# Later w_out loads in the second FFN, split first x tiles, and the last two LayerNorms spread over three engines

## The chip, the cores and the metric

One Trainium2 chip, 8 cores. Each core runs the same program on its own batch element (a 2048 x 1024 activation); no data passes between cores during the run. The metric is the device time of the slowest core in microseconds, the median of several runs. The kernel before takes 1278.68 us (three runs, 1277.39 to 1280.91).

## What is computed

One decoder layer, post-norm, on x of shape (8, 2048, 1024):

```python
h = LN1(ALPHA * x + 0.5 * swiglu(x, w_ffn1_in, w_ffn1_out))      # FFN of width 2816
h = LN2(ALPHA * h + parallel_mixer(h))                            # HGRN2 scan heads + causal pooling
h = LN3(ALPHA * h + memory_attention(h, mem))                     # 4 heads into 256 memory tokens
h = LN4(ALPHA * h + 0.5 * swiglu(h, w_ffn2_in, w_ffn2_out))
# swiglu(h) = (silu(h @ w_gate) * (h @ w_up)) @ w_out ;  LN(z) = (z - mean) * rsqrt(var + eps) * g + b
```

## The kernel before, in words

**Tiling.** The tokens of a core are 16 tiles of 128. The whole work is 64 tile numbers `g`: 0 to 15 the first FFN, 16 to 31 the mixer, 32 to 47 the attention, 48 to 63 the second FFN. Each `g` ends in a residual sum and a LayerNorm in one of four f32 buffers `zt[0..3]`. For `g` below 48 the result is stored to the DRAM tensor `resid`, cast to bf16 (`nb`, two buffers; L804 on VectorE, L812 on GpSimd for the attention's tiles) and turned into the next stage's transposed operand by a DMA transpose from SyncE's queue (L822). For the last 16 tiles the result goes to `out`.

**Order.** There is no scheduler at run time. Every piece of work is a Python generator that yields a planned time before each piece; `weave` merges the generators of one engine by these times, and that is the order of the engine's in-order queue. A yielded number therefore sets only the order, semaphores set when a piece may run. All DMAs that cast f32 to bf16 (every weight load) are issued from GpSimd (POOL), in order with its arithmetic. Loads and stores of `zt`, the transposes L822 of LayerNorm results and the transposes L2196 of the attention's probabilities are issued from SyncE (SP).

**Attention into second FFN.** The second FFN's first half (1024 tokens, `f=1, half=0`) has 44 steps, each a "gate" and an "up" product of 8 matmuls of 512 columns. Steps 0 to 3 need tokens 0 to 511 and stand among the attention's products; step 4, the fifth, at planned time `F2`, needs the transposed LayerNorm results of tiles 36 to 39 (`xt_done`). The weights come through four buffers `wi` (`ffn_wi_pool`, L1440). The output weights, `wo`, are 22 slices `j` of 128 x 1024, 512 KB of f32 in DRAM and 256 KB as bf16 in SBUF, loaded by `ffn_wo_pool` (L1452); they are first read by the sums `t_sums_dve` (L1241), in four chunks, long after step 4. In `F2 + 7.2 * j - 28.0`, slices 0 to 3 stand before `F2`.

**Start.** x tiles 0 to 3 come in f32 into `zt` by plain DMAs: 0 and 2 from SP, 1 and 3 from ACT (ScalarE's queue), 2 waiting for 0 and 3 for 1. They are cast on VectorE (L845), transposed on TensorE (L581), copied (L877). The first matmuls (L916) need tiles 0 and 1 and the first weight slice.

**End.** The second FFN's output is made by a seven-product scheme on pairs of token tiles: per pair the products `P1, V1, R1, V2, R2, P2, V3` (L1324, 11 matmuls each, the last `V3` in two column halves). For the last pair, `n == 7`, `za` is tile 59's buffer (`zt[2]`, place 62 in the order `SEQ`) and `zb` tile 63's (`zt[3]`, place 63). The residual sums are VectorE's (L1374 for `R2`, L1378 and L1380 for `P2`, L1392 for `V3`) and GpSimd's (L1405 for `z_b1`, L1409 for `z_a0`). Each LayerNorm is `bn_stats` (L729, L722, L1394), `bn_aggr` (L735), on GpSimd a variance plus eps (L753) and a power of -0.5 (L755), then on VectorE centring times gain (L794, or L787 by halves for the last tile) and scaling plus shift (L799, or L790 by halves).

Of the kernel before, what the change touches and what calls it, by code (L numbers as in the profile page):

```python
# [310 lines left out]
def build():  # L311
# [28 lines left out]
    with st:  # L340
# [311 lines left out]
        def x_first_sp(e):  # L652
            for tt in (0, 2):
                yield -100.0 + 1.5 * tt
                if tt:
                    e.wait_ge(sem("x_first0"), 16)
                e.dma_start(out=zt[tt], in_=x_d[tt * 128:(tt + 1) * 128, :]).then_inc(sem(f"x_first{tt}"), 16)

        def x_first_act(e):
            for tt in (1, 3):  # L660
                yield -101.5 + 1.5 * tt
                if tt == 3:
                    e.wait_ge(sem("x_first1"), 16)
                e.dma_start(out=zt[tt], in_=x_d[tt * 128:(tt + 1) * 128, :]).then_inc(sem(f"x_first{tt}"), 16)

        def ln_store_sp(e):
            for n, g in enumerate(SEQ):
                yield ln_at(g, "store")
                rows = slice((g % 16) * 128, (g % 16) * 128 + 128)
                if n == 63:  # L670
                    for c in range(2):
                        e.wait_ge(sem("ln_out"), n + 1 + c)
                        e.dma_start(out=out_d[rows, 512 * c:512 * c + 512], in_=zt[n % 4][:, 512 * c:512 * c + 512]).then_inc(
                            sem(f"z_store{n % 4}"), 16)
                    continue
                e.wait_ge(sem("ln_out"), n + 1)
                e.dma_start(out=(out_d if g >= 48 else res_d)[rows, :], in_=zt[n % 4]).then_inc(sem(f"z_store{n % 4}"), 16)
# [97 lines left out]

        def ln_norm_dve(e):
            for n, g in enumerate(SEQ):
# [3 lines left out]
                g_by, s_by, name = norm_of(g)  # L781
                yield ln_at(g, "cen")
                e.wait_ge(sem("ln_rstd"), n + 1)
                if n == 63:
                    for c in range(2):
# [3 lines left out]
                        e.wait_ge(sem("ln_cen"), n + 1 + c)  # L789
# [50 lines left out]
        def x_cast_dve(e):  # L840

            for tt in range(4):
                yield t_x(tt) - 0.5 - tt % 2
                e.wait_ge(sem(f"x_first{tt}"), 16)
# [484 lines left out]
        def pair_copy_act(e):  # L1329
            for half in range(2):  # L1330
                for p in range(4):
# [9 lines left out]
                    e.activation(sg[0], ps(key), AF.Identity).then_inc(free(key), 1)  # L1341

        def pair_res_dve(e):
            for half in range(2):
                for p in range(4):
# [28 lines left out]
                    e.scalar_tensor_tensor(za[:, 0:512], za[:, 0:512], ALPHA, ps(k), ALU.mult, ALU.add).then_inc(free(k), 1)  # L1374
                    k = ("P2", half, p)
                    yield t_prod(half, p, "P2") + PR + 0.1
                    e.wait_ge(full(k), after(k))
                    e.scalar_tensor_tensor(zb[:, 0:512], zb[:, 0:512], ALPHA, ps(k), ALU.mult, ALU.add)  # L1378
                    e.wait_ge(sem("z_b1"), n + 1)
                    e.tensor_tensor(zb[:, 512:1024], zb[:, 512:1024], ps(k), ALU.subtract).then_inc(free(k), 1)  # L1380
# [7 lines left out]
                    e.wait_ge(free(("P2", half, p)), after(("P2", half, p)))  # L1388
# [7 lines left out]
        def pair_res_pool(e):  # L1396
            for half in range(2):
                for p in range(4):
# [6 lines left out]
                    e.tensor_tensor(zb[:, 512:1024], zb[:, 512:1024], sg[1], ALU.add).then_inc(sem("z_b1"), 1)  # L1405
                    k = ("R2", half, p)
# [813 lines left out]
        def _(e):  # L2220
            weave(x_first_act(e), const_act(e), s_u4_act(e), s_seed_act(e), s_gate_late_act(e), s_u2_act(e), s_gate_act(e), x_xt_act(e), ffn_silu_act(e, 0), prep_act(e),
                  mix_proj_act(e), mix_log_act(e), mix_exp_act(e), mix_decay_act(e), mix_osq_act(e), mix_on_act(e), mix_pool_act(e),
                  att_exp_act(e), att_norm_act(e), att_et_act(e), ffn_silu_act(e, 1), pair_copy_act(e), ln_sums_act(e))
# [9 lines left out]
        def _(e):  # L2233
            weave(ln_gain_pool(e), const_pool(e), x_load_pool(e), ffn_wi_pool(e, 0), ffn_wo_pool(e, 0), ln_stat_pool(e), ln_nb_pool(e), prep_load_pool(e),
                  mix_load_pool(e), att_load_pool(e), mix_decay_pool(e), mix_sb_pool(e), mix_orstd_pool(e),
                  ffn_wi_pool(e, 1), ffn_wo_pool(e, 1), pair_res_pool(e))

        @block.sync
        def _(e):
            weave(x_first_sp(e), const_sp(e), ln_load_sp(e), ln_store_sp(e), ln_tr_sp(e), prep_store_sp(e),  # L2240
                  mix_kt_sp(e), mix_on_sp(e), att_et_sp(e))
            for b in range(4):
                e.wait_ge(sem(f"z_store{b}"), 16 * (16 + b // 3))
# [68 lines left out]
```

## Time and profile before

| | |
|---|---|
| median of three runs | 1278.68 us |
| the profiled execution, its own time | 1280.57 us |
| its span, slowest core (core 0) | 1279.0 us |
| spans of the 8 cores | 1279.0, 1272.8, 1273.7, 1266.5, 1269.5, 1276.4, 1278.4, 1275.4 us |
| TensorE matmul busy | 1218.8 us (95% of the span) |
| VectorE, ScalarE, GpSimd busy | 870.1, 471.1, 288.2 us |
| mean granted TensorE clock | 0.991 to 0.996 of full speed |

The span is from the first to the last instruction of a core; 1.57 us of the profiled execution's time lie outside it. TensorE is busy nearly all the time, so what changes the time is where it stands idle, where its clock is lower, and what lies before its first and after its last matmul. Times in rows are microseconds from the start of the span unless marked ns.

### The profile page before, as it was taken

What the parts mean: (1) busy time and instruction counts of PE and PEld (TensorE: products, weight loads), DVE (VectorE), ACT (ScalarE), POOL (GpSimd) and SP (SyncE); (2) the same over time, 40 slices, a digit from 0 to 9 for tenths busy, and PEclk for the clock granted to TensorE, in tenths of its full rate; (3) what the DMA queues carried; (4) which work ended last, traced back from release to release, by engine and by line L of the source; (5) the groups of instructions that cost most, each with busy time, mean ns of one, the idle gap of its engine ahead of it and who ended that gap; (6) DMA issues with size and microseconds to landing.
All of it is one profiled execution on the core that took longest, in us unless ns stands there. A gap on an engine that the chain in (4) does not pass through costs nothing.

```text
span 1279.0 us, 22473 instructions; the slowest of 8 cores (1266.5 to 1279.0 us)
## 1 busy us (share of the span) xinstructions
PE 1218.8 (95%) x6183; PEld 583.8 (46%) x6303; DVE 870.1 (68%) x1352; ACT 471.1 (37%) x981; POOL 288.2 (23%) x475
## 2 busy tenths in 40 slices
PE   5999999999999999999998989899999999999995
PEld 4444445545544444444444444344444444444442
DVE  2876655645565665588787898666676686767786
ACT  1454501145553005635363544322211234444321
POOL 2352220000000102232333442212311242000142
PEclk9999999999999999999999999999999999999998
DMA  8899999598776956344478579999985432555131
GB/s 161 133 142 155 170 209 213 124 165 145 144 142 146 212 136 158 105 125 99 125 183 218 155 181 208 178 178 175 185 142 132 112 119 67 83 91 92 67 132 66
DMA packets 124901, 184.59 MB, mean 144 GB/s; under 512 B 79472, under 2 KB 83568, under 8 KB 122224
## 3 DMA queue, kind: packets, MB, share of 16 engines
q0 software_dynamic: 25920, 89.21, 41.4%
q1 hardware_dynamic: 98576, 92.89, 26.7%
q8 instruction: 59, 0.97, 0.3%
q10 hardware_dynamic: 288, 1.05, 0.3%
q14 instruction: 58, 0.48, 0.1%
HBM read 202.45 MB, written 39.39 MB: 189 GB/s over the span
## 4 chain that ended last, share of the span: by engine, by line
PE 80%; DMA 6%; DVE 5%; issue 5%; ACT 2%; POOL 1%; SPq 0%; DVEq 0%; ACTq 0%; POOLq 0%
PE ps L573 33%; PE ps L1077 26%; PE ps L1206 12%; PE ps L1324 6%; DMA k2s<-arena 3%; DMA arena<-arena 1%; DMA arena<-wf_in 1%; DMA arena<-x 1%; DMA out<-arena 1%; DVE arena L1809 1%; PE ps L581 1%; PE ps L930 1%; DVE arena L799 1%; DVE arena L689 0%; DVE arena L729 0%
## 5 line engine op out<-in xcount | busy, mean ns | idle before, releaser
L573 PE MATMUL ps<-arena 128*128 128x512 bf16 (+2 forms) x2568 | 536.3, 363 | 17.9 <-ACT arena L2183 4.9
L573 PEld LDWEIGHTS ps<-arena 128*128 128x128 bf16 x2624 | 248.1, 98 | 290.0 <-issue 25.4
L1077 PE MATMUL ps<-arena 128*128 128x512 bf16 x1643 | 369.0, 379 | 7.6 <-ACT arena L1110 3.3
L1077 PEld LDWEIGHTS ps<-arena 128*128 128x128 bf16 x1680 | 163.4, 98 | 198.5 <-issue 9.0
L1206 PE MATMUL ps<-arena 128*128 128x512 bf16 x688 | 153.9, 379 | 0.8
L1440 POOL DMA_DIRECT2D arena<-wf_in x87 | 47.1, 542 | 398.7 <-PE ps L1077 241.0
L1324 PE MATMUL ps<-arena 128*128 128x512 bf16 (+1 forms) x616 | 133.3, 375 | 0.9 <-DVE arena L1356 0.3
L794 DVE SCALAR_TENSOR_TENSOR arena<-arena 128x1024 f32<-128x1024 f32 x63 | 80.8, 1282 | 47.4 <-POOL arena L755 47.3
L1206 PEld LDWEIGHTS ps<-arena 128*128 128x128 bf16 x704 | 68.6, 98 | 80.6 <-issue 0.5
L689 DVE SCALAR_TENSOR_TENSOR arena<-arena,ps 128x512 f32<-128x512 f32 x96 | 65.5, 682 | 56.0 <-PE ps L1206 39.8
L1324 PEld LDWEIGHTS ps<-arena 128*128 128x128 bf16 x627 | 61.1, 98 | 72.7 <-issue 1.8
L799 DVE SCALAR_TENSOR_TENSOR arena<-arena 128x1024 f32<-128x1024 f32 x63 | 81.7, 1297 | 2.6 <-DVE arena L794 2.4
L956 ACT ACTIVATE arena<-ps 128x512 f32<-128x512 f32 x44 | 26.3, 597 | 147.5 <-PE ps L573 147.4
L1031 DVE TENSOR_TENSOR arena<-arena 128x512 bf16<-128x512 bf16 x60 | 26.4, 441 | 74.3 <-PE ps L1077 53.6
L729 DVE BATCH_NORM_STATS2 arena<-arena 128x6 f32<-128x512 f32 x98 | 67.7, 691 | 12.3 <-DVE arena L689 10.1
L753 POOL TENSOR_SCALAR arena<-arena 128x1 f32<-128x1 f32 x50 | 16.0, 320 | 210.3 <-DVE arena L735 210.2
L1150 ACT ACTIVATE arena<-ps 128x512 f32<-128x512 f32 x60 | 35.8, 597 | 65.3 <-PE ps L1077 65.3
L1124 ACT ACTIVATE arena<-ps 128x512 f32<-128x512 f32 x60 | 35.8, 597 | 63.4 <-PE ps L1077 59.5
L1168 DVE TENSOR_TENSOR arena<-arena,ps 128x512 f32<-128x512 f32 x60 | 41.2, 686 | 22.9 <-PE ps L1077 22.6
L974 DVE SCALAR_TENSOR_TENSOR arena<-arena,ps 128x512 bf16<-128x512 f32 x56 | 38.5, 687 | 18.3 <-PE ps L573 13.5
L1185 DVE SCALAR_TENSOR_TENSOR arena<-arena 128x512 bf16<-128x512 f32 x60 | 43.0, 717 | 10.6 <-DVE arena L1168 10.2
L1176 DVE SCALAR_TENSOR_TENSOR arena<-arena 128x512 bf16<-128x512 f32 x60 | 41.5, 691 | 12.3 <-ACT arena L1150 11.9
(163 smaller groups left out, 1183.4 us busy)
## 6 DMA issues: line engine op xcount, KB each, us to landing
arena<-wf_in POOLq DMA_DIRECT2D x87, 512.0 KB, 7.5
resid<-arena SPq DMA_DIRECT2D x48, 512.0 KB, 5.2
arena<-resid SPq DMA_DIRECT2D x48, 512.0 KB, 4.3
arena<-wf_out POOLq DMA_DIRECT2D x44, 256.0 KB, 8.0
arena<-x SPq DMA_DIRECT2D x18, 512.0 KB, 7.6
out<-arena SPq DMA_DIRECT2D x15, 512.0 KB, 2.9
arena<-lngb POOLq DMA_DIRECT2D x12, 512.0 KB, 8.2
arena<-wmi POOLq DMA_DIRECT2D x4, 1024.0 KB, 13.3
```

The costliest lines, as they stand in the source:

```text
L573: ins = e.matmul(out, l, r, start=(i == 0), stop=(i == n - 1))
L689: e.scalar_tensor_tensor(zt[n % 4][:, cs], zt[n % 4][:, cs], ALPHA, ps(key), ALU.mult, ALU.add).then_inc(free(key), 1)
L729: e.bn_stats(moments[n % 2][:, 6 * nh:6 * nh + 6], zt[n % 4][:, nh * 512:nh * 512 + 512]).then_inc(sem("ln_mom"), 1)
L794: e.scalar_tensor_tensor(z, z, s[:, 0:1], g_by, ALU.add if n in ACT_STATS else ALU.subtract, ALU.mult).then_inc(sem("ln_cen"), 1)
L799: e.scalar_tensor_tensor(z, z, s[:, 3:4], s_by, ALU.mult, ALU.add).then_inc(sem("ln_out"), 1)
L1077: ins = e.matmul(ps(key), left[:, k, :], right[:, k, :], start=(k == 0 and name in ("sP1", "sP7")), stop=(k == 3), skip_group_check=True)
L1168: e.tensor_tensor(u2(q), u2(q), ps(key), ALU.add).then_inc(free(key), 1)
L1176: e.scalar_tensor_tensor(H[:, hslot(f, DJ[f, half] + q), TG:2 * TG], sg[0], 0.5, u4(q), ALU.mult, ALU.mult).then_inc(sem("s_h1"), 1)
L1185: e.scalar_tensor_tensor(H[:, hslot(f, DJ[f, half] + q), 0:TG], r1(q), 0.5, u2(q), ALU.mult, ALU.mult).then_inc(sem("s_h0"), 1)
L1206: ins = e.matmul(ps(key), H[:, hslot(f, j), t0:t0 + 128], wo[:, j, nh * 512:(nh + 1) * 512], start=(j == 0), stop=(j == JC - 1), skip_grou ...
L1324: ins = e.matmul(out, left[:, sm, :], right[:, m, n0:n1], start=(m == 0 and (name in ("P1", "V1", "R1") or k[0] == "ylast")), stop=(m == 1 ...
L1440: e.dma_start(out=wi[ld % 4].rearrange("p k n -> p (k n)"), in_=wf_in_d[f][ld % JC]).then_inc(sem(f"f{f}_wi{ld % 4}"), 16)
```

## The change

Three separate edits.

1. `ffn_wo_pool`, second FFN: slice `j` is planned at `F2 + 5.0 + 6.2 * j` for `j < 18`, and `F2 + 9.0 + 6.0 * j` above, in place of `F2 + 7.2 * j - 28.0` and `F2 + 7.0 * j - 26.0`.
2. x tiles 0 and 1 are each loaded as two column halves, the left halves of both from SP, the right ones of both from ACT.
3. At the end: ScalarE copies the last `P2` negated out of PSUM, GpSimd adds that copy to tile 63 in place of VectorE's subtraction; VectorE makes `z_a0` of the last pair in place of GpSimd; tile 59 is centred in place by ScalarE, multiplied by the gain by GpSimd in halves, and scaled and shifted by VectorE in halves, the second half behind all of tile 63. The stores of both tiles go by halves.

```diff
         def x_first_sp(e):
-            for tt in (0, 2):
-                yield -100.0 + 1.5 * tt
-                if tt:
-                    e.wait_ge(sem("x_first0"), 16)
-                e.dma_start(out=zt[tt], in_=x_d[tt * 128:(tt + 1) * 128, :]).then_inc(sem(f"x_first{tt}"), 16)
+            for tt in range(2):
+                yield -100.0 + 0.1 * tt
+                e.dma_start(out=zt[tt][:, 0:512], in_=x_d[tt * 128:(tt + 1) * 128, 0:512]).then_inc(sem(f"x_first{tt}"), 16)
+            yield -97.0
+            e.wait_ge(sem("x_first0"), 32)
+            e.dma_start(out=zt[2], in_=x_d[256:384, :]).then_inc(sem("x_first2"), 16)
...
         def ln_store_sp(e):
+                if n == 62:
+                    for k, (m, c) in enumerate(((62, 0), (63, 0), (63, 1), (62, 1))):
+                        rows = slice((SEQ[m] % 16) * 128, (SEQ[m] % 16) * 128 + 128)
+                        e.wait_ge(sem("ln_out"), 63 + k)
+                        e.dma_start(out=out_d[rows, 512 * c:512 * c + 512], in_=zt[m % 4][:, 512 * c:512 * c + 512]).then_inc(
+                            sem(f"z_store{m % 4}"), 16)
+                    return
...
                 e.bn_aggr(stat[n % 4][:, 0:2], moments[n % 2] if n < 63 else moments4).then_inc(sem("ln_var"), 1)
+                if n == 62:
+                    e.wait_ge(sem("ln_var"), made)
+                    e.tensor_scalar(zsum[:, 2:3], stat[n % 4][:, 0:1], -1.0, None, ALU.mult).then_inc(sem("last_mean"), 1)
...
+        def ln_last_act(e):
+            yield ln_at(SEQ[62], "std") + 0.1
+            e.wait_ge(sem("last_mean"), 1)
+            e.activation(zt[62 % 4], zt[62 % 4], AF.Identity, bias=zsum[:, 2:3]).then_inc(sem("last_cen"), 1)
+
+        def ln_last_pool(e):
+            z = zt[62 % 4]
+            for c, at in enumerate((ln_at(SEQ[62], "nrm"), ln_at(63, "std") + 0.1)):
+                yield at
+                cs = slice(512 * c, 512 * c + 512)
+                e.wait_ge(sem("last_cen"), 1)
+                e.wait_ge(sem("ln_gain3"), 16)
+                e.tensor_tensor(z[:, cs], z[:, cs], gain[:, cs], ALU.mult).then_inc(sem("last_gain"), 1)
...
         def ln_norm_dve(e):
+                if n == 62:
+                    yield ln_at(SEQ[63], "var") + 0.2
+                    e.wait_ge(sem("ln_rstd"), n + 1)
+                    e.wait_ge(sem("last_gain"), 1)
+                    e.wait_ge(sem("ln_shift3"), 16)
+                    e.scalar_tensor_tensor(z[:, 0:512], z[:, 0:512], s[:, 3:4], s_by[:, 0:512], ALU.mult, ALU.add).then_inc(
+                        sem("ln_out"), 1)
+                    continue
                         e.scalar_tensor_tensor(z[:, cs], z[:, cs], s[:, 3:4], s_by[:, cs], ALU.mult, ALU.add).then_inc(
                             sem("ln_out"), 1)
+                    z, s, cs = zt[62 % 4], stat[62 % 4], slice(512, 1024)
+                    e.wait_ge(sem("last_gain"), 2)
+                    e.scalar_tensor_tensor(z[:, cs], z[:, cs], s[:, 3:4], s_by[:, cs], ALU.mult, ALU.add).then_inc(sem("ln_out"), 1)
...
         def pair_copy_act(e):
+            key = ("P2", 1, 3)
+            e.wait_ge(full(key), after(key))
+            e.activation(sg[0], ps(key), AF.Identity, scale=-1.0).then_inc(sem("p2_neg"), 1)
...
         def pair_res_pool(e):
+                    if (half, p) == (1, 3):
+                        e.wait_ge(sem("z_b1"), 8)
+                        e.wait_ge(free(("V2", half, p)), after(("V2", half, p)))
+                        e.wait_ge(sem("p2_neg"), 1)
+                        e.tensor_tensor(zb[:, 512:1024], zb[:, 512:1024], sg[0], ALU.add).then_inc(sem("p2_added"), 1)
+                        continue
...
         def ffn_wo_pool(e, f):
-                    yield F2 + (7.2 * j - 28.0 if j < 18 else 7.0 * j - 26.0)
+                    yield F2 + (5.0 + 6.2 * j if j < 18 else 9.0 + 6.0 * j)
```

GpSimd's queue around the second FFN's fifth step. `wf2_out` is a slice of w_out, `wf2_in` a slice for the gate steps (the first row of it here is the one that waits for step 4's "up" product), `lngb` gain and shift, CAST the bf16 copy of a LayerNorm result. Before:

```order
L607 DMA arena<-lngb 128x1024
L608 DMA arena<-lngb 128x1024
L812 CAST arena<-arena 128x1024
L1452 DMA arena<-wf2_out 128x1024
L753 TENSOR_SCALAR arena<-arena 128x1
L755 TENSOR_TENSOR arena<-arena 128x1
L812 CAST arena<-arena 128x1024
L1452 DMA arena<-wf2_out 128x1024
```

And after, from the same place, to the first w_out slice:

```order
L607 DMA arena<-lngb 128x1024
L608 DMA arena<-lngb 128x1024
L845 CAST arena<-arena 128x1024
L760 TENSOR_SCALAR arena<-arena 128x1
L762 TENSOR_TENSOR arena<-arena 128x1
L845 CAST arena<-arena 128x1024
L760 TENSOR_SCALAR arena<-arena 128x1
L762 TENSOR_TENSOR arena<-arena 128x1
L845 CAST arena<-arena 128x1024
L1492 DMA arena<-wf2_in 128x2048
L760 TENSOR_SCALAR arena<-arena 128x1
L762 TENSOR_TENSOR arena<-arena 128x1
```

Before, five w_out slices stand ahead of that weight slice; now none does, and the first one comes behind the last row shown.

VectorE's queue from the last pair's `R2` sum. Before (the last L794 and L799 are tile 59's, L787 and L790 tile 63's):

```order
L1374 SCALAR_TENSOR_TENSOR arena<-arena,ps 128x512
L729 BN_STATS arena<-arena 128x6
L735 BN_AGGR arena<-arena 128x2
L1378 SCALAR_TENSOR_TENSOR arena<-arena,ps 128x512
L1380 TENSOR_TENSOR arena<-arena,ps 128x512
L722 BN_STATS arena<-arena 128x6 x2
L794 SCALAR_TENSOR_TENSOR arena<-arena 128x1024
L1392 TENSOR_TENSOR arena<-arena,ps 128x256
```

And after:

```order
L1412 SCALAR_TENSOR_TENSOR arena<-arena,ps 128x512
L1415 TENSOR_TENSOR arena<-arena 128x512
L733 BN_STATS arena<-arena 128x6
L739 BN_AGGR arena<-arena 128x2
L742 TENSOR_SCALAR arena<-arena 128x1
L1421 SCALAR_TENSOR_TENSOR arena<-arena,ps 128x512
L726 BN_STATS arena<-arena 128x6 x2
L1437 TENSOR_TENSOR arena<-arena,ps 128x256
```

L1380 and L794 are gone from between the `P2` sum and the first `V3` sum; L1415 and L742 are new ahead of it. Further on, L799 (1024 columns) is replaced by L809 (512 columns), and one more half, L824, stands last.

GpSimd's queue at the end, after (L1456 adds the `P2` copy, L796 multiplies by the gain; before, L1409 stood for the first row and the L796 rows were not there):

```order
L1456 TENSOR_TENSOR arena<-arena 128x512
L760 TENSOR_SCALAR arena<-arena 128x1
L762 TENSOR_TENSOR arena<-arena 128x1
L796 TENSOR_TENSOR arena<-arena 128x512
L760 TENSOR_SCALAR arena<-arena 128x1
L762 TENSOR_TENSOR arena<-arena 128x1
L796 TENSOR_TENSOR arena<-arena 128x512
```

The first L796 now stands ahead of the two small operations that make tile 63's 1/std.

## Rows read from the trace of the kernel before

**Rows 1.** Spans and granted clock of cores 0 and 6

```profile
core 0: 1279.0 us, clock 0.993
...
core 6: 1278.4 us, clock 0.991
```

**Rows 2.** Timeline of TensorE, core 0: start, duration, instructions, in brackets the idle time before

```profile
809.02 3.61 PE L573 MATMUL ps<-arena 128*128 128x512 bf16 x16 [1.09 <-DMA arena<-arena]
815.73 14.58 PE L573 MATMUL ps<-arena 128*128 128x512 bf16 x58 [3.10 <-DMA arena<-arena]
```

**Rows 3.** The same, core 6, the same place in the program

```profile
816.01 24.28 PE L573 MATMUL ps<-arena 128*128 128x512 bf16 x99 [9.54 <-DMA arena<-arena]
```

**Rows 4.** Chain that ended last, core 0, two of its pieces of 49 matmuls

```profile
789.85 10.74 PE ps L573 x49
...
815.73 12.42 PE ps L573 x49
```

**Rows 5.** Core 0, 815 to 820: busy times, then granted clock, DMA share, GB/s

```profile
815.00:820.00 5.00, 4.27 (x12) 1.69 (x14) 0.63 (x1) 0.60 (x1) 0.00 (x0) 0.66 1.12 306
```

**Rows 6.** Chain of waits behind step 4, core 0, then core 6

```profile
801.11 3.14 SPq L2196
...
805.45 9.72 DMA arena<-arena
...
799.90 15.38 DMA arena<-arena
```

**Rows 7.** DMA queues and issues, core 0, 785 to 816: packets, MB, share of 16 engines

```profile
q1 hardware_dynamic: 6566, 4.07, 65.3%
q0 software_dynamic: 1002, 2.36, 43.0%
...
arena<-wf_out POOLq DMA_DIRECT2D x5, 256.0 KB, 5.8
```

**Rows 8.** Issue to landing of L822, core 0: 785 to 815, then 760 to 785

```profile
DMA to landing us min/median/max: 8.7/9.3/9.7
...
DMA to landing us min/median/max: 4.7/5.0/6.6
```

**Rows 9.** Core 0: last probability transpose, its landing, first eviction of its product

```profile
899.00 1.23 SPq L2196 DMA_TRANSPOSE arena<-arena  x1
...
DMA to landing us min/median/max: 3.2/3.2/3.2
...
910.71 0.69 DVE L689 SCALAR_TENSOR_TENSOR arena<-arena,ps 128x512 f32<-128x512 f32 x1 [0.29 <-PE ps L573]
```

**Rows 10.** Timeline of core 0, the end

```profile
1253.31 0.58 ACT L1341 ACTIVATE arena<-ps 128x512 f32<-128x512 f32 x1
...
1254.89 9.68 PE L1324 MATMUL ps<-arena 128*128 128x512 bf16 x55 [0.29 <-DVE arena L1356]
...
1256.68 2.18 POOL L1405 TENSOR_TENSOR arena<-arena 128x512 f32<-128x512 f32 x1 [2.22 <-DVE arena L1361]
...
1260.17 0.67 DVE L1374 SCALAR_TENSOR_TENSOR arena<-arena,ps 128x512 f32<-128x512 f32 x1
1260.98 1.27 POOL L1409 TENSOR_TENSOR arena<-arena 128x512 f32<-128x512 f32 x1 [2.12 <-DVE arena L1374]
1262.42 0.69 DVE L729 BATCH_NORM_STATS2 arena<-arena 128x6 f32<-128x512 f32 x1 [1.58 <-POOL arena L1409]
...
1266.63 0.41 DVE L1392 TENSOR_TENSOR arena<-arena,ps 128x256 f32<-128x256 f32 x1
...
1269.02 1.12 POOL L753 TENSOR_SCALAR arena<-arena 128x1 f32<-128x1 f32 x1 [4.41 <-DVE arena L735]
...
1270.96 0.75 DVE L787 SCALAR_TENSOR_TENSOR arena<-arena 128x512 f32<-128x512 f32 x1 [0.90 <-POOL arena L755]
...
1273.34 0.75 DVE L790 SCALAR_TENSOR_TENSOR arena<-arena 128x512 f32<-128x512 f32 x1
```

**Rows 11.** Start, timeline of TensorE, core 5: the first matmuls on a weight slice

```profile
13.47 3.57 PE L916 MATMUL ps<-arena 128*128 128x256 bf16 x16 [3.16 <-DMA arena<-wf_in]
```

More of the change, by code:

```diff
@@ L652, in x_first_sp @@
         def x_first_sp(e):
-            for tt in (0, 2):
-                yield -100.0 + 1.5 * tt
-                if tt:
-                    e.wait_ge(sem("x_first0"), 16)
-                e.dma_start(out=zt[tt], in_=x_d[tt * 128:(tt + 1) * 128, :]).then_inc(sem(f"x_first{tt}"), 16)
-        def x_first_act(e):
[L660 to L664, printed above, removed]
+            for tt in range(2):
[4 more added lines that the diff above has]
+            e.dma_start(out=zt[2], in_=x_d[256:384, :]).then_inc(sem("x_first2"), 16)
+        def x_first_act(e):
+            for tt in range(2):
+                yield -100.0 + 0.1 * tt
+                e.dma_start(out=zt[tt][:, 512:1024], in_=x_d[tt * 128:(tt + 1) * 128, 512:1024]).then_inc(
+                    sem(f"x_first{tt}"), 16)
+            yield -97.0
+            e.wait_ge(sem("x_first1"), 32)
+            e.dma_start(out=zt[3], in_=x_d[384:512, :]).then_inc(sem("x_first3"), 16)
         def ln_store_sp(e):
@@ L668, in ln_store_sp @@
                 yield ln_at(g, "store")
-                rows = slice((g % 16) * 128, (g % 16) * 128 + 128)
[L670 to L675, printed above, removed]
+                if n == 62:
[5 more added lines that the diff above has]
+                    return
+                rows = slice((g % 16) * 128, (g % 16) * 128 + 128)
                 e.wait_ge(sem("ln_out"), n + 1)
@@ L1341, in pair_copy_act @@
                     e.activation(sg[0], ps(key), AF.Identity).then_inc(free(key), 1)
+            yield t_prod(1, 3, "P2") + PR + 0.1
+            key = ("P2", 1, 3)
+            e.wait_ge(full(key), after(key))
+            e.wait_ge(free(("V1", 1, 3)), after(("V1", 1, 3)))
+            e.activation(sg[0], ps(key), AF.Identity, scale=-1.0).then_inc(sem("p2_neg"), 1)
         def pair_res_dve(e):
@@ L1374, in pair_res_dve @@
                     e.scalar_tensor_tensor(za[:, 0:512], za[:, 0:512], ALPHA, ps(k), ALU.mult, ALU.add).then_inc(free(k), 1)
+                    if n == 7:
+                        e.wait_ge(free(k), after(k))
+                        e.tensor_tensor(za[:, 0:512], za[:, 0:512], sg[1], ALU.add).then_inc(sem("z_a0"), 1)
                     k = ("P2", half, p)
@@ L1377, in pair_res_dve @@
                     e.wait_ge(full(k), after(k))
-                    e.scalar_tensor_tensor(zb[:, 0:512], zb[:, 0:512], ALPHA, ps(k), ALU.mult, ALU.add)
-                    e.wait_ge(sem("z_b1"), n + 1)
-                    e.tensor_tensor(zb[:, 512:1024], zb[:, 512:1024], ps(k), ALU.subtract).then_inc(free(k), 1)
+                    if n == 7:
+                        e.wait_ge(sem("p2_neg"), 1)
+                    ins = e.scalar_tensor_tensor(zb[:, 0:512], zb[:, 0:512], ALPHA, ps(k), ALU.mult, ALU.add)
+                    if n < 7:
+                        e.wait_ge(sem("z_b1"), n + 1)
+                        ins = e.tensor_tensor(zb[:, 512:1024], zb[:, 512:1024], ps(k), ALU.subtract)
+                    ins.then_inc(free(k), 1)
                     k = ("V3", half, p)
@@ L1387, in pair_res_dve @@
                         continue
-                    e.wait_ge(free(("P2", half, p)), after(("P2", half, p)))
+                    e.wait_ge(sem("p2_added"), 1)
                     for c, kc in enumerate((k, ("ylast", 0))):
@@ L1405, in pair_res_pool @@
                     e.tensor_tensor(zb[:, 512:1024], zb[:, 512:1024], sg[1], ALU.add).then_inc(sem("z_b1"), 1)
+                    if (half, p) == (1, 3):
+                        yield t_prod(half, p, "P2") + PR + 0.8
+                        e.wait_ge(sem("z_b1"), 8)
+                        e.wait_ge(free(("V2", half, p)), after(("V2", half, p)))
+                        e.wait_ge(sem("p2_neg"), 1)
+                        e.tensor_tensor(zb[:, 512:1024], zb[:, 512:1024], sg[0], ALU.add).then_inc(sem("p2_added"), 1)
+                        continue
                     k = ("R2", half, p)
```

10 lines of the change are left out of this document (5 added, 5 removed).

## The prediction, made before the changed kernel ran

> **What bounds the kernel now.** I read the spans first: core 0 has the longest, and core 6 is 0.6 us behind it [rows 1]. TensorE is busy for 95% of the span, so I then asked the timeline of TensorE where it stands still in the stretch that the first edit touches. There it stops twice on core 0, for 1.09 and 3.10 us, both times for a DMA that moves data within SBUF, a transpose [rows 2]. Counting the products of the program from there, the first stop is attention tile 41 waiting for its probabilities, and the second is the fifth gate step waiting for tile 39's transposed LayerNorm result. Core 6 stops at the second place alone, for 9.54 us [rows 3]. A stop has a second price: 49 matmuls take 12.42 us behind it where 49 took 10.74 us before it, 1.68 us more [rows 4], and the granted clock is 0.66 in that stretch, partly at the lower level of 1.2 GHz, after TensorE had been idle for 3.10 us [rows 5].
>
> The chain of waits says what is late: on core 0 a transpose needs 3.14 us to be issued where such an instruction elsewhere takes 1.23 us [rows 6, 9], and the one behind it lands 9.72 us after its issue, on core 6 15.38 us [rows 6]. The DMA view gives the surroundings: between 785 and 816 us the queue of the transposes takes 65.3% of the 16 engines and GpSimd's takes 43.0%, together 108%, and five w_out slices are issued there [rows 7]. In the 25 us before, with no w_out slice issued, the same transposes land after 5.0 us in the median and 6.6 at most, against 9.3 and 9.7 [rows 8].
>
> **Part 1, the w_out loads.** The five slices leave this stretch; the first now waits behind the weight slice that waits for step 4 itself. They are 1.31 of the 2.36 MB of GpSimd's queue (5 x 256 KB; bytes as written), so about 55% of 43.0%, 24 points of the 108. The rest is about 84%. How late is tile 39's transpose then? From below, the 5.0 us of the quiet stretch; from above, the 9.7 of now [rows 8]. I take 6 to 7.5 us, nearer to the quiet stretch, since gain and shift loads and more transposes than there remain. It also starts earlier: the 3.14 us issue shrinks towards 1.23, and the casts on GpSimd wait for earlier transposes that land sooner. So it is issued at about 803.5 instead of 805.45 and lands near 810 to 811. TensorE ends the products ahead of step 4 at 815.73 - 3.10 = 812.63; without the first stop it is 811.54. The landing is just in time, and both stops go. Core 0 gains 1.09 + 3.10 + 1.68 = 5.87 us, at least 0 if nothing lands earlier. Core 6, which stopped longer, gains more, so core 0 stays the slower of the two: it would be at 1273.1, core 6 at no more than 1278.4 - 9.54 = 1268.9 [rows 1, 3].
>
> What is late next? All 22 slices now go in after step 4, one per 6.2 us of plan where 18 went one per about 7. Their consumers are far: the sums of the weights start their last chunk some 160 us of plan behind step 4, and the last slice is planned at 135. The other users of that time are the attention's transposes. The last one is issued at 899.00 and lands 3.2 us later; its product's first half is evicted at 910.71 right behind its end, so with 8 matmuls of 0.22 us it began at about 908.9, 6.7 us after the landing [rows 9]. I price a few more microseconds of landing there at nothing; the cover is those 6.7 us.
>
> **Part 2, the x halves.** Same bytes, same two queues, one more issue each. Tile 0 is complete earlier and tile 1 at about the same time. On core 5 the first matmuls wait 3.16 us for the weight slice, not for x [rows 11], so x in front of that wait is worth nothing there. Tile 2, asked for earlier, may bring the next transposes forward or take bandwidth from that very weight slice. No row shows such halves. I bound the gain by 1 us and the loss by 1 us, a third of the wait, and take 0.
>
> **Part 3, the end.** I walk VectorE's queue on core 0 from the `R2` sum, which ends at 1260.84 (1260.17 + 0.67). Now it waits 1.58 us for GpSimd's `z_a0` before the statistics at 1262.42 [rows 10]. After: about 0.2 for the semaphore, L1415 about 0.67 (nearest row: the sum before it), 0.2 again, so the statistics start at 1261.9, 0.5 earlier. With the aggregate and the negated mean, estimated at 0.2 each and 0.2 between, the `P2` sum starts at about 1263.4 and ends at 1264.0. GpSimd's add of the `P2` copy starts when ScalarE has copied, 0.58 us behind `P2`'s end; The last matmul ends at 1264.57, and `V3` is 22 matmuls of 256 columns, at half of a 512-column one (10.74 / 49 = 0.22 us [rows 4]) 2.4 us together, so `P2` ended near 1262.2 and the add runs from about 1263.0. GpSimd's add of 512 columns took 1.27 and 2.18 us [rows 10], so it ends at 1264.3 to 1265.2. The first `V3` sum starts at about 1265.1 instead of 1266.63, 1.5 us earlier, and GpSimd could start tile 63's variance at 1267.5 instead of 1269.02.
>
> From there GpSimd matters. Between the two 1/std it now multiplies half a tile (1.27 to 2.18 us) that waits for ScalarE's centring of 1024 columns; that ends near 1264.6, no wait. GpSimd is then free at 1267.5 to 1268.4. The variance operation took 1.12 us beside a VectorE operation [rows 10]. I put tile 63's 1/std at 1269.5 (start between 1267.5 and 1268.4, the variance between a quarter of a microsecond and 1.12, the power and its waits 0.8: 1270.96 - 1269.02 - 1.12) against 1270.96 now. VectorE has done L809 by then. The four halves of tile 63 take 3.13 us as now (1270.96 to 1274.09), to 1272.6, and L824 adds about 0.7. The last arithmetic ends at 1273.3 instead of 1274.09. With the variance on its quick side it is 1272.3. I take 1.0 us gained. Bounds: 1.8 if both GpSimd operations are fast, 0 if all are slow. The 4.9 us from there to the end stay (1279.0 - 1274.09).
>
> **A rule weighed against these rows.** The 2.18 us add ran beside a VectorE operation with two SBUF inputs, the 1.27 us one beside none [rows 10]. The Trainium skill, GPSIMD Engine Reference, Key points, says that GpSimd shares its SBUF interfaces with VectorE and contends with VectorE instructions that have two SBUF inputs. By that rule the new GpSimd work at the end is dear whenever L809, L817 or L820 runs beside it, and the sum would lose the gain of part 3, 1.0 us.
>
> **The sum.** 5.87 + 0 + 1.0 = 6.9 us off the profiled execution's 1280.57, so 1273.7. The median of the runs is 1.89 us lower than that execution, so **1271.8 us**.
>
> **Rivals.** (a) *GpSimd slows at the end.* All its new operations take 2.18 us, and 1/std of tile 63 comes at about 1270.3: part 3 gives 0 and the time is 1272.8. For it: one of the two rows. Against it: beside L1456 stand mostly operations that read PSUM. (b) *The transposes are late by themselves.* Their own queue holds 65.3% and one of them follows a 512 KB load and a 512 KB store directly; then tile 39 lands only 1 to 2 us earlier, a stop of 2 us stays with most of the clock loss, the gain is about 2.5 + 1.0, and the time is 1275.2; it can be as little as 1277.7. Against it: 5.0 us in the stretch without w_out [rows 8]. (c) *The denser loads behind step 4 catch the attention's transposes; slower.* The cover is 6.7 us [rows 9]. If a landing grows from 3.2 past 9.9 us, TensorE stops at an attention product; a landing like core 6's 15.38 [rows 6] would stop it for 5.5 us, with 1.7 us of clock. Two such stops on one core are 14.4 us against 6.9 gained: 1286. One alone gives 1279.0, no change. It decides from landings of 10 us on. Against it: most of these transposes already run beside w_out loads and none stops TensorE.
>
> **How the numbers follow.** Forecast 0.55, (a) 0.20, (b) 0.20, (c) 0.05. The forecast's own range is 1269 to 1274 (part 2 by 1 either way, part 3 from 0 to 1.8, and which core is slowest). The range for 8 in 10 reaches over (a) and most of (b), and lower for executions in which a long stop such as core 6's had set the time: 1268 to 1276.5. A measurement of this kernel tells about 0.3% from no change, 3.8 us: faster means below 1274.8, so the forecast, (a) and a small part of (b), 0.78; same 0.18; slower 0.04.
>
> **What would show it.** In the profile after: no w_out issue between 780 us and step 4; L822 landing in 5 to 7.5 us there; no idle time of TensorE at attention tile 41 and step 4, and a granted clock of 1.00 through it; issue of L2196 back at 1.23 us. At the end: first `V3` sum about 0.5 us behind the last matmul instead of 2.1, last VectorE operation about 8.6 us behind it instead of 9.5. At the start: L1077's first start scattered over cores as before. The prediction is wrong if step 4 still waits for a DMA, if L689 evictions after 820 wait on a TensorE that waits for a transpose, or if the slowest core is slow by something that none of the three parts touches.

## The result, and the profile after

The changed kernel came out slower, not faster, by 0.4 to 1%. In the first measurement its median was 1295.88 us (1288.38 to 1301.34, four executions), where 1271.8 was forecast, against 1279.8 us for the kernel before: ratio 1.0097, 95% interval 1.0059 to 1.0134. Measured again later, over more executions, the ratio was 1.0042 (1.0001 to 1.0083). Comparisons and counts leave out executions in which the cores of one die ran at a lower clock, and those over 1.5% above the fastest of the same kernel; the second rule can only hide stalls, so it favours the versions that stall.

The cores tell more than the time, which is that of the slowest of eight. These are the spans and clocks of the profiled execution (its own time 1288.38 us):

```profile
core 0: 1264.3 us, clock 0.995
core 1: 1286.6 us, clock 0.991
core 2: 1270.2 us, clock 0.996
...
core 5: 1265.4 us, clock 0.997
core 6: 1272.9 us, clock 0.995
core 7: 1265.4 us, clock 0.995
```

Core 0 is 14.7 us shorter than in the trace before [rows 1], and three cores are below 1266 us. Core 1 alone sets the time. Over 127 executions of the kernel before the median core took 1274.2 us; over 11 of the changed kernel it took 1270.2 us. But 19 of these 88 cores (22%) were above 1280 us, against 96 of 1016 (9%) before. The typical core became faster, and more cores became much slower.

TensorE's timeline on core 1 (start, duration, instructions, idle time before), then on core 0, through the places of [rows 2]:

```profile
781.41 57.14 PE L573 MATMUL ps<-arena 128*128 128x512 bf16 x264
841.77 15.70 PE L573 MATMUL ps<-arena 128*128 128x512 bf16 x72 [3.22 <-DMA arena<-arena]
870.69 29.48 PE L573 MATMUL ps<-arena 128*128 128x512 bf16 x127 [13.21 <-DMA arena<-arena]
```

```profile
777.85 122.33 PE L573 MATMUL ps<-arena 128*128 128x512 bf16 x555
```

Both stops near step 4 are gone on both cores. Core 0 then runs 122 us without one. Core 1 stops twice, again for transposes, 16.4 us together (3.22 + 13.21). The weight slice that waits for step 4 is issued at 813.22 us on this core; in the trace before it came 5.65 us behind the start of step 4 (821.38 - 815.73), so step 4 starts near 808 us here, and the stops begin about 30 and 50 us behind it. The chain of waits on core 1 says why (start, duration, what):

```profile
823.76 2.89 SPq L2248
...
826.81 1.66 SPq L621
...
829.05 14.92 SPq L855
...
844.12 26.23 DMA arena<-arena
```

L2248 is the probability transpose (L2196 before), L855 the LayerNorm transpose (L822 before), L621 the residual load. SP needed 14.92 us to issue one LayerNorm transpose. The probability transpose behind it on SP's queue was issued at 844.12 and landed 26.23 us later. It was issued 20.4 us behind the one before it (844.12 - 823.76); on core 0 in the second measurement the same two were issued 16.9 us apart (821.84 and 838.70).

The windows of core 1 show the whole core's DMA in this state (busy times, then granted clock, DMA share, GB/s):

```profile
800.00:815.00 15.00, 15.00 (x71) 6.81 (x70) 11.86 (x19) 4.83 (x14) 3.32 (x7) 1.00 0.62 127
815.00:830.00 15.00, 15.00 (x72) 6.77 (x70) 8.96 (x14) 5.21 (x15) 3.39 (x6) 1.00 1.17 133
830.00:845.00 15.00, 11.78 (x55) 5.20 (x54) 7.50 (x11) 4.72 (x14) 2.66 (x4) 1.00 1.28 169
845.00:860.00 15.00, 12.47 (x58) 5.49 (x56) 9.48 (x15) 3.92 (x12) 4.42 (x8) 1.00 1.31 89
860.00:875.00 15.00, 4.31 (x12) 1.59 (x13) 0.79 (x2) 0.00 (x0) 0.06 (x1) 0.54 1.20 147
```

And the kernel before, core 0, whose step 4 starts at 815.73 [rows 2], at the same times:

```profile
800.00:815.00 15.00, 11.49 (x52) 4.92 (x51) 12.23 (x20) 4.80 (x15) 4.55 (x7) 1.00 1.22 218
815.00:830.00 15.00, 14.21 (x58) 6.22 (x61) 6.61 (x9) 3.42 (x11) 3.06 (x6) 0.89 0.70 150
830.00:845.00 15.00, 14.95 (x70) 6.80 (x70) 9.13 (x13) 3.97 (x12) 1.74 (x4) 1.00 0.79 173
```

Before, the share was 1.22 in the stretch that ends at step 4, and 0.70 and 0.79 behind it. Now it is 0.62 in the stretch with step 4 in its middle and 1.17, 1.28, 1.31 behind. In the last of these three the engines are at their fullest and move least, 89 GB/s. The share alone does not mark the core that stops: from 815 to 830 us it is 1.09 to 1.23 on all eight cores of the changed kernel, and 0.53 to 0.84 on those of the kernel before, and seven of the eight cores now finish below 1274 us. The end of core 0, to be read against [rows 10]:

```profile
1244.70 6.45 PE L1357 MATMUL ps<-arena 128*128 128x512 bf16 x40
...
1249.64 1.28 POOL L1456 TENSOR_TENSOR arena<-arena 128x512 f32<-128x512 f32 x1 [4.20 <-ACT arena L1379]
...
1251.20 0.41 DVE L1437 TENSOR_TENSOR arena<-arena,ps 128x256 f32<-128x256 f32 x1
...
1251.92 1.26 POOL L796 TENSOR_TENSOR arena<-arena 128x512 f32<-128x512 f32 x1
...
1253.58 0.66 POOL L760 TENSOR_SCALAR arena<-arena 128x1 f32<-128x1 f32 x1 [0.40 <-DVE arena L739]
...
1254.92 1.26 POOL L796 TENSOR_TENSOR arena<-arena 128x512 f32<-128x512 f32 x1
1255.07 1.66 DVE L817 SCALAR_TENSOR_TENSOR arena<-arena 128x512 f32<-128x512 f32 x1 [0.91 <-POOL arena L762]
...
1257.50 0.75 DVE L817 SCALAR_TENSOR_TENSOR arena<-arena 128x512 f32<-128x512 f32 x1
...
1259.02 0.74 DVE L824 SCALAR_TENSOR_TENSOR arena<-arena 128x512 f32<-128x512 f32 x1
```

### The profile page after: what moved, and what is told of

The parts are those of the page before. It is cut to its first block, busy times and chain, and to the rows that moved or that the text cites. A ratio compares the mean times of both kernels' runs of the same rounds, so it can differ in the third digit from the quotient of the medians.

```text
span 1286.6 us, 22613 instructions; the slowest of 8 cores (1264.3 to 1286.6 us)
## 1 busy us (share of the span) xinstructions
PE 1223.7 (95%) x6303; PEld 582.9 (45%) x6303; DVE 870.1 (68%) x1353; ACT 473.2 (37%) x983; POOL 289.3 (22%) x477
## 4 chain that ended last, share of the span: by engine, by line
PE 81%; DVE 5%; DMA 4%; issue 4%; SPq 3%; ACT 1%; POOL 1%; DVEq 0%; ACTq 0%; POOLq 0%
PE ps L573 32%; PE ps L1110 28%; PE ps L1239 12%; PE ps L1357 6%; DMA arena<-arena 2%; SPq L855 2%; DMA arena<-x 1%; DMA arena<-wf_in 1%; PE ps L581 1%; DVE arena L733 0%; DVE arena L1307 0%; PE ps L963 0%; DVE arena L1861 0%; DVE arena L827 0%; ACT arena L777 0%
## 5 line engine op out<-in xcount | busy, mean ns | idle before, releaser
L573 PE MATMUL ps<-arena 128*128 128x512 bf16 (+2 forms) x2624 | 539.8, 362 | 26.6 <-DMA arena<-arena 16.9
L1110 PE MATMUL ps<-arena 128*128 128x512 bf16 x1680 | 371.7, 379 | 0.8 <-DVE arena L1007 0.7
L1110 PEld LDWEIGHTS ps<-arena 128*128 128x128 bf16 x1680 | 163.5, 98 | 193.3 <-issue 3.3
L827 DVE SCALAR_TENSOR_TENSOR arena<-arena 128x1024 f32<-128x1024 f32 x62 | 79.5, 1282 | 46.7 <-POOL arena L762 46.6
L832 DVE SCALAR_TENSOR_TENSOR arena<-arena 128x1024 f32<-128x1024 f32 x62 | 80.4, 1297 | 2.6 <-DVE arena L827 2.4
```

The costliest lines, as they stand in the source:

```text
L573: ins = e.matmul(out, l, r, start=(i == 0), stop=(i == n - 1))
L827: e.scalar_tensor_tensor(z, z, s[:, 0:1], g_by, ALU.add if n in ACT_STATS else ALU.subtract, ALU.mult).then_inc(sem("ln_cen"), 1)
L832: e.scalar_tensor_tensor(z, z, s[:, 3:4], s_by, ALU.mult, ALU.add).then_inc(sem("ln_out"), 1)
L1110: ins = e.matmul(ps(key), left[:, k, :], right[:, k, :], start=(k == 0 and name in ("sP1", "sP7")), stop=(k == 3), skip_group_check=True)
```

## The experiments

The line that all but two of them edit is the planned place of w_out slice j, in us behind F2 (step 4). "Cores over 1280" counts the cores of all executions compared whose span was over 1280 us. Ratios are to the kernel before on the same chip; the groups of versions were measured on different chips.

**Which part.** First, part 1 alone on the kernel before, and the changed kernel with the old places (parts 2 and 3 alone).

```diff
-yield F2 + (7.2 * j - 28.0 if j < 18 else 7.0 * j - 26.0)
+yield F2 + (5.0 + 6.2 * j if j < 18 else 9.0 + 6.0 * j)   # on the kernel before; the reverse on the changed one
```

> The kernel before with part 1 alone: w_out slice j planned at 5.0 + 6.2 j behind step 4 (9.0 + 6.0 j from 18 on), x tiles and the end as before. Theory A (the w_out loads behind step 4 delay the transposes of the attention): all of the loss is here, 1290 to 1297 us, and the profile shows TensorE idle for transposes between 830 and 900 us, with transposes landing 15 us or more after their issue. Rival B (x halves or the end cost the time): 1272 to 1276 us, no such stops. Rival C (the cores, no longer held up at step 4, disturb each other whatever w_out does): as theory A in this run; the pair e2, e3 tells it from A.

> The changed kernel with the w_out schedule of before (slice j at 7.2 j - 28), so the x halves and the shared end alone. Theory A: the stop at step 4 is back (3 to 10 us on the slower cores), the later stops are gone, and part 3 gives its 1 us: 1277 to 1280 us. Rival B: 1290 us or more.

Part 1 alone: 1.0039 (1.0000 to 1.0078), 6 of 40 cores over 1280. Core 5 of its profile:

```profile
867.21 81.52 PE L573 MATMUL ps<-arena 128*128 128x512 bf16 x368 [13.44 <-DMA arena<-arena]
```

Parts 2 and 3 alone: 0.9993 (0.9971 to 1.0014), all eight cores stopped at step 4 again, for 3.23 to 7.26 us, and no later stop. The loss is part 1's; rival B falls. For part 1 alone the interval begins at 1.0000, but its median, 1291.28 us, and the stops are those that theory A expected.

**Where the loads may stand.** Next, the pace before (7.2 us) from 5.0 on, and nothing for 60 us.

```diff
-yield F2 + (5.0 + 6.2 * j if j < 18 else 9.0 + 6.0 * j)
+yield F2 + (5.0 + 7.2 * j if j < 12 else 91.4 + 5.0 * (j - 12))   # e3
+yield F2 + 60.0 + 3.6 * j                                         # e4
```

> The changed kernel with w_out slice j at 5.0 + 7.2 j behind step 4 for the first 12 slices and 5 us apart behind them: nothing ahead of step 4, and the pace of before while the attention's transposes run. If it is the pace of 6.2 that makes the later stops (theory A, first form), 1270 to 1275 us, with the transposes behind 820 us landing in 5 to 9 us in the median. If it is the first slices standing directly beside the fused weight's own loads behind step 4 (theory A, second form), or the lost stop (rival C), 1288 to 1297 us with stops of 5 us or more between 840 and 890 us.

> The changed kernel with w_out slice j at 60 + 3.6 j behind step 4: neither ahead of step 4 nor in the 60 us behind it. Both forms of theory A: no stop at step 4, none in the 60 us behind it; 1270 to 1276 us, unless the denser loads behind 60 catch the last transposes of the attention, which would be seen as a stop near 890 to 910 us and about 1278 us. Rival C (the lost stop itself): the later stops come without any w_out load, 1285 us or more.

The slower pace: 0.9983 (0.9940 to 1.0026), 8 of 72 over 1280, with stops of 20.96 and 13.48 us on two cores, and a median of 1286.87 us where 1270 to 1275 was expected if the pace was all. So the pace of 6.2 is not the whole cause. Nothing for 60 us: 0.9971 (0.9953 to 0.9989), no core over 1280, and no stop between 780 and 900 us: the lost stop at step 4 does no harm by itself, and rival C falls. But VectorE then waited for the late w_out slices and one LayerNorm transpose landed after 32.86 us; core 1 stopped for 7.58 us:

```profile
948.22 43.97 PE L573 MATMUL ps<-arena 128*128 128x512 bf16 x192 [7.58 <-DVE arena L1000]
```

**The places of before, without the five in front.** Four kernels on one chip.

```diff
+yield F2 + (8.0 + 7.2 * j if j < 13 else 38.2 + 4.6 * j)     # e6
+yield F2 + (7.2 * j - 28.0 if j < 5 else 6.2 * j - 23.0)     # e7
+yield F2 + 30.0 + 4.9 * j                                    # e8
```

> The changed kernel itself once more, beside the three below on one chip: the share of cores that stop in the attention behind step 4, over many executions. From the first executions: a median core near 1268 us, about one core in five over 1280 us, and so a slowest core of 1288 to 1297 us. If the early executions were an accident of one chip, 1272 to 1280 us.

> The changed kernel with nothing ahead of step 4 and, behind it, slices at the very places that the kernel before had there (8.0 + 7.2 j for 13 slices), the missing five only at the end, 98 us and more behind step 4. Theory D (the pause at step 4 lets the queues run empty, and without it the same loads find them full): 1281 to 1290 us, with stops of 5 us and more near 840 to 880 us on some cores though not one load there is new. Theory A (it is the slices directly behind step 4, at 5.0 and on, or their pace): 1270 to 1276 us, no such stops.

> The changed kernel with the five slices back ahead of step 4 and the slices behind it 6.2 us apart instead of 7.2: the pause at step 4 and the denser pace together. Theory D: the pause of 3 to 10 us is back, the queues are emptied by it, and the pace does no more harm: 1277 to 1282 us, no stop near 870 us. Theory A in its form of the pace: both stops, 1288 to 1300 us.

> The changed kernel with slice j at 30 + 4.9 j behind step 4: the 30 us behind the step are free of these loads, and then they come denser than in any other version until 133. If what matters is that the two stretches in which the DMA engines are over 100% busy already (15 us on either side of step 4) stay free of them, 1270 to 1275 us, below every other version, with no stop of over 3 us on a core. If the pace alone decides, worse than the changed kernel: 1290 us or more.

The changed kernel: 1.0042. With 8.0 + 7.2 j: **0.9954 (0.9919 to 0.9990)**, the median core at 1265.8 us, 1 of 56 over 1280. Theory D fell: the same loads in the same places do no harm without the pause. The stop together with the pace of 6.2: 1.0000, 6 of 64. From 30 on with 4.9 us: 1.0060 (1.0031 to 1.0089), 14 of 64. The first 30 us are quiet, and the later, denser loads give stops at 870 to 920 us instead:

```profile
870.68 19.11 PE L573 MATMUL ps<-arena 128*128 128x512 bf16 x78 [2.13 <-DMA arena<-arena]
892.79 12.25 PE L573 MATMUL ps<-arena 128*128 128x512 bf16 x55 [2.99 <-DMA arena<-arena]
916.84 35.71 PE L573 MATMUL ps<-arena 128*128 128x512 bf16 x149 [11.81 <-DMA arena<-arena]
```

**Three microseconds.** 5.0 + 7.2 j and 8.0 + 7.2 j differed by 0.3%. Were they different at all?

```diff
+yield F2 + (16.0 + 7.2 * j if j < 12 else 41.2 + 4.9 * j)                        # e9
-yield F2 + (7.2 * j - 28.0 if j < 18 else 7.0 * j - 26.0)                        # e11, the kernel before
+yield F2 + (8.0 + 7.2 * j if j < 13 else 38.2 + 4.6 * j)
```

> The changed kernel with slices at 16 + 7.2 j behind step 4 for 12 slices and 4.9 us apart behind them: the pace of the kernel before, started a little later still. If the load of the 33 us behind step 4 decides (812 to 845 us), fewer cores stop than with the first slice at 8: 1270 to 1275 us. If the later, denser slices (4.9 us apart from 100 on) matter as they did when they came at 60 or 30, stops near 910 to 950 us: 1277 us or more.

> The schedule of 8.0 + 7.2 j on the changed kernel once more, beside the two others that differ from it in one thing: 1272 to 1278 us, 0.3 to 0.6% below the kernel before.

> The kernel before with the schedule of 8.0 + 7.2 j alone, x tiles and the end as before. If parts 2 and 3 give their 1 us, this is 1 us above the changed kernel with the same schedule (1273 to 1279); if they give nothing, the two are equal.

> The schedule of 5.0 + 7.2 j on the changed kernel once more, beside 8.0 + 7.2 j: three microseconds apart, which puts the first slice directly behind the weight slice that waits for step 4. If that slice is what fills the 33 us behind step 4, 1280 to 1287 us, and a share of the DMA engines over 1.0 from 812 to 845 us on most cores, against 0.9; if the two were only different by chance, both the same.

From 16: 0.9960 (0.9927 to 0.9993), with stops of 3 us near 978 us for the late sums of the weights, and 8.15 us for a weight slice on its one profiled core over 1280. From 8: 0.9945 (0.9912 to 0.9978), 1 of 80 over 1280. From 8 on the kernel before: 0.9949 (0.9908 to 0.9989), 1 of 64. From 5: 0.9993 (0.9943 to 1.0042), 9 of 64. The difference is repeated, though the intervals of e10 and e12 overlap (e10 is e6 once more, e12 is e3). Parts 2 and 3 are too small to show between e10 and e11; the median cores, 1266.8 and 1267.8, are 1 us apart.

**Which slice.** I took the one at 5.0 for the cause, since it stands between the two weight slices behind step 4.

```diff
+yield F2 + (8.0 + 6.2 * j if j < 18 else 12.0 + 6.0 * j)                         # e13
+yield F2 + (5.0 if j == 0 else 0.8 + 7.2 * j if j < 14 else 33.6 + 4.6 * j)      # e14
```

> The changed kernel with its whole w_out schedule moved back by 3 us and nothing else: 8.0 + 6.2 j (12.0 + 6.0 j from 18 on). On GpSimd's queue the first slice then stands behind the second weight slice after step 4 instead of between the first and the second. If that one place decides, 1272 to 1278 us, and few cores over 1280 us; if the pace of 6.2 us decides, 1283 to 1295 us as with the changed kernel.

> The schedule of 8.0 + 7.2 j with one slice more at its head, at 5.0, directly behind the weight slice that waits for step 4 (and one fewer at its end). If the first slice decides, 1282 to 1292 us, with cores stopped for 5 us and more at transposes between 830 and 880 us; if not, 1273 to 1278 us like the schedule without it.

It was not. With the slice at 5.0 and the slower pace: **0.9933 (0.9905 to 0.9961)**, 1276.41 us, 0 of 88 cores over 1280, the fastest version of all and 0.67% faster than the kernel before. Without that slice but at 6.2 us: 0.9988 (0.9940 to 1.0036), 5 of 56, median 1286.14 us. That median is the one expected if the pace of 6.2 us decides, so e13 alone does not tell the pace from a place that both share. So I laid GpSimd's queues side by side. In every version that starts directly behind step 4 and gained nothing, a slice stands behind the 1/std operations at L762, where GpSimd waits for VectorE. Core 1 of the changed kernel (timeline of GpSimd):

```profile
820.23 0.53 POOL L1492 DMA_DIRECT2D arena<-wf_in  x1 [4.67 <-PE ps L573]
...
821.74 0.53 POOL L1504 DMA_DIRECT2D arena<-wf_out  x1
828.68 0.22 POOL L760 TENSOR_SCALAR arena<-arena 128x1 f32<-128x1 f32 x1 [6.41 <-DVE arena L739]
829.05 0.57 POOL L762 TENSOR_TENSOR arena<-arena 128x1 f32<-128x1 f32 x1
830.38 0.62 POOL L1504 DMA_DIRECT2D arena<-wf_out  x1 [0.76 <-issue]
837.40 0.53 POOL L1492 DMA_DIRECT2D arena<-wf_in  x1 [6.40 <-PE ps L573]
```

In e14, core 0, three slices stand ahead of that wait and none behind it before the next weight slice:

```profile
813.90 0.62 POOL L1504 DMA_DIRECT2D arena<-wf_out  x1
819.19 0.53 POOL L1492 DMA_DIRECT2D arena<-wf_in  x1 [4.67 <-PE ps L573]
819.72 0.53 POOL L1504 DMA_DIRECT2D arena<-wf_out  x1
...
821.24 0.53 POOL L1504 DMA_DIRECT2D arena<-wf_out  x1
...
836.36 0.62 POOL L1492 DMA_DIRECT2D arena<-wf_in  x1 [7.77 <-PE ps L573]
```

**That slice alone, both ways.** One slice moved by 2.2 us of plan: out of the place in the changed kernel, into it in e14.

```diff
+yield F2 + (15.2 if j == 2 else 5.0 + 6.2 * j if j < 18 else 9.0 + 6.0 * j)      # e15
+yield F2 + (5.0 if j == 0 else 17.4 if j == 2 else 0.8 + 7.2 * j if j < 14 else 33.6 + 4.6 * j)  # e16
```

> The changed kernel with one w_out slice moved and nothing else: the third goes from 17.4 to 15.2 us behind step 4, which on GpSimd's queue puts it two tiny operations ahead, directly behind the second slice, some 7 us earlier in the trace (near 821 instead of 828 us). All versions slower than expected had a slice between 827 and 831 us, beside the issue of a LayerNorm transpose; the fast ones had none between 823 and 836 us. If that place decides: 1273 to 1279 us, no core stopped for more than 5 us near 868 us. If the pace of 6.2 us over the whole attention decides: 1283 to 1290 us.

> The converse on the fastest version so far (slices at 5.0, 8.0, 15.2 and on by 7.2): its third slice alone from 15.2 to 17.4, so again at about 828 us. If that place decides, some cores stop at a transpose near 860 to 880 us, and the time is 1282 to 1290 us; if the pace decides, 1273 to 1278 us.

Out of the place: 0.9970 (0.9936 to 1.0004), 2 of 64 over 1280, median 1280.11 us, 1 us above the range expected if the place decides and 3 us below that of the pace. Its interval just touches that of the changed kernel measured later (1.0001 to 1.0083). Into the place: 1.0022 (0.9987 to 1.0056), 12 of 88, where the same kernel without it had 0 of 88; the two intervals of e14 and e16 do not meet, though they come from two chips. On core 3 of e16 SP again needs 14.74 us for a LayerNorm transpose, whose issue begins 2 us ahead of the slice (829.25):

```profile
822.63 3.35 SPq L2248 DMA_TRANSPOSE arena<-arena  x1
...
827.22 14.74 SPq L855 DMA_TRANSPOSE arena<-arena  x1
842.12 5.36 SPq L2248 DMA_TRANSPOSE arena<-arena  x1
```

One long issue is not the whole of it. Core 5 of e15, without the slice there, has one as well, and the next transposes behind it recover; that core stops for 1.93 us and ends at 1268.2 us:

```profile
825.86 14.09 SPq L855 DMA_TRANSPOSE arena<-arena  x1
840.11 6.72 SPq L2248 DMA_TRANSPOSE arena<-arena  x1
```

What separates the versions is the landing of the next probability transposes, those issued from 832 to 852 us. It reached 12 us or more on 10 of the 56 profiled cores with a slice behind L762 (the seven measurements counted next), and on none of the 48 of the six without. Seven of those 56 cores were over 1280 us. Six of them had such a landing, of 26.2 to 34.7 us, and stopped for 12.81 to 20.96 us. The seventh, in e13, had not: it stopped for a weight slice (4.90 us) and for VectorE (4.89 us), so e13's loss is not shown to be this one.

The seven measurements with a slice there and no stop at step 4 (the two of the changed kernel, e1, e3, e12, e13, e16) together: 59 of 408 cores over 1280 (14.5%), and 34 of 51 executions with such a core. The six without, and with nothing ahead of step 4 (e6, e9, e10, e11, e14, e15): 7 of 440 (1.6%), and 7 of 55 executions. This leaves out e4 and e8, which have no slice there either but denser loads later: 0 of 56 and 14 of 64. It also leaves out e7, which has a slice there but keeps the stop at step 4: 6 of 64. So the place is one way into such stops and not the only one. The grouping was also made after e1 to e14 were seen; only e15 and e16 test it. The pace may have a part of its own: e15, which keeps the 6.2 us, gained less than e14, though their intervals overlap.

## Why the prediction was wrong

**Part 1, the stop at step 4: right.** No w_out issue from 780 us to step 4; the LayerNorm transposes of 785 to 812 us landed after 5.8 to 7.5 us in the median on the eight cores (7.1 on core 0), with 5 to 7.5 forecast and 7.5 to 9.6 before (9.3 on core 0 [rows 8]); the clock was 1.00 through step 4; L2248 at 810.48 took 1.22 us to issue. Where no later stop follows, the size of the sum, 6.9 us, fits as well: the median core of e14 is 7.1 us below that of the kernel before (1267.1 against 1274.2). The changed kernel's own median core gained 4.0 us.

**"What is late next?": the step that failed.** It priced a few more microseconds of landing behind step 4 at nothing, with 6.7 us of cover, and gave its opposite, rival (c), 0.05. That rival happened, with its mechanism: stops of TensorE at transposed operands. The term put at nothing measured 16.4 us of stops on core 1, the longer one behind a landing of 26.23 us. Two grounds of the step were wrong.
- The cover and the landing of 3.2 us were read at 899 us, at the last probability transpose [rows 9], and stood for all of them. The one that failed was issued at 844, behind a LayerNorm transpose on the same queue. What grew first on that core was the issue on SP, from 2 to 15 us, and the next transpose waited for that before its own landing began. The sum had no term for it, although the trace before showed its small form, 3.14 us [rows 6].
- "Most of these transposes already run beside w_out loads and none stops TensorE" was true of other places: on all eight cores of its trace the kernel before has no slice behind that 1/std either (L755 there). And its share was only 0.70 there. I counted the slices of the stretch that was relieved, and none of the stretch that received the work.

**The slowest of eight.** The sum was that of one core of one execution. Rival (c) was priced for a core, 1279 for one stop, and given 0.05 as if that were the whole chance. If a core is over 1280 us with a chance of 14.5%, and the cores are independent, at least one of eight is in 1 - 0.855^8 = 71% of executions; at 1.6% it is 12%. Counted were 34 of 51 (67%) and 7 of 55 (13%). The kernel before lies between: 9.4% of its cores, so 55%, and 72 of 127 executions (57%) counted. So a stall on one core in seven decides the time, and the 4 to 7 us that the other cores gain are not seen.

**Part 2, 0 us: right.** TensorE's first matmuls began at 5.84 to 7.69 us instead of 7.34 to 8.64, and the wait for the weight slice took it back: first start of L1110 at 34.1 to 37.4 us, where L1077 had 31.5 to 37.3. On core 6:

```profile
12.80 3.57 PE L949 MATMUL ps<-arena 128*128 128x256 bf16 x16 [2.03 <-DMA arena<-wf_in]
```

**Part 3, 1.0 us: 1.25 measured, in part by luck.** From the last matmul to the end of the span it was 14.39 to 14.50 us on the eight cores before, and 13.14 to 13.22 now; last VectorE operation 8.61 us behind it, with 8.6 forecast and 9.5 before. The first `V3` sum came 0.05 us behind the last matmul, not 0.5. Rival (a) did not come: GpSimd's new operations took 1.26 to 1.28 us, not 2.18, and tile 63's 1/std was there 3.8 us behind the last matmul (1254.95 - 1251.15) instead of the 4.9 forecast (1269.5 - 1264.57). VectorE paid instead: L817 took 1.66 us beside L796 and 0.75 us without it, the same on all eight cores. The Trainium skill, GPSIMD Engine Reference, Key points, says that GpSimd and VectorE contend when the latter reads two SBUF inputs. The trace agrees, with 0.9 us on VectorE's side; the sum by that rule, no gain, did not come. So 8.61 us met the forecast because two errors nearly cancel, a 1/std that came 1.1 us sooner and 0.9 us more on VectorE. On core 0 the arithmetic gave 0.91 us (9.52 to 8.61 us behind the last matmul), and 0.37 us lie behind it (4.91 to 4.54 us), which the prediction held unchanged.

**What stays open.** How one slice beside these transposes slows them: the experiments show that its place in the queue matters, and not the way. Why one core is caught and its neighbour with the same queue is not, and why the state lasts some 50 us once it is there (829 to 882 us on core 1). The Trainium skill, DMA: Bandwidth & Descriptors, Queues, rings and completion order, says that each DMA engine alternates between its queues packet by packet. No run here separates that from other causes.

## What to carry to other kernels

When a load leaves a crowded stretch, read the stretch that receives it with the same care: its DMA share, which transfer each queue issues there, and how long the *issue* takes. A planned time says less than the place in the queue; 2.2 us of plan moved a slice across a wait, 7 us in the trace, and that was worth 0.9% of the whole kernel one way (e14 against e16) and 0.7% the other (the changed kernel against e15), each pair on two chips. And where the time is the maximum over eight cores, ask of every new stall how often one core of eight will have it, and look at the spans of all cores before trusting the median core's gain.

## What the runs showed of the hardware

A state of the DMA in which the packets of SP's queue, which holds the transposes and the loads and stores of `zt`, take about twice as long. From 812 to 845 us, core 1 of the changed kernel, core 2 of the same execution, then core 1 of e10 (packets, MB, share of 16 engines):

```profile
q1 hardware_dynamic: 3565, 2.81, 62.2%
q0 software_dynamic: 766, 2.02, 56.0%
```

```profile
q1 hardware_dynamic: 4864, 3.41, 41.0%
```

```profile
q0 software_dynamic: 738, 2.14, 49.3%
q1 hardware_dynamic: 4468, 3.06, 40.8%
```

SP's queue (q1) moved fewer packets in more time: 62.2 / 3565 against 40.8 / 4468 is 1.9 times as much per packet, and 1.7 times per byte; GpSimd's queue, 56.0 / 766 against 49.3 / 738, 1.1 times. Against core 2 of the same execution it is 2.1 times; the six cores without long landings lie between 0.0084 and 0.0123% per packet, cores 1 and 6 at 0.0174 and 0.0201%. A busy share is therefore no measure of what was moved: 1.31 went with 89 GB/s here, and 1.08 with 222 GB/s on core 0 from 830 to 845 us. The issue of a transpose on SP grew from about 2 us to 14.92 and 17.00 us on core 1, and each later DMA of SP was issued only behind it.
